# Sample tokens' block choice moved from the end of attention into the routing loop; spill results stored in the next pass

## The diff under test

Attention: the sum of the last head's keys, the sample gates, the block choice and the row indices move from the last attention iteration and the stretch behind it into routing tiles 3, 4 and 5. Only the product that spreads the sample queries stays in attention, now in iterations 9 and 10 and copied to SBUF. The eight units move from tiles 2 to 9 to tiles 7 to 12, two of them in tiles 7 and 9; values get three buffers. The loads of the residual rows move from attention to the end of it and the routing stage, in groups of four tiles with a semaphore each. The token lists are zeroed by an early DMA of their own, so that the scatters no longer wait for the 60 zeroing stores into `yrows`; the first expert's row gathers wait for those instead. Rank products move from bank 7 to bank 6.

Experts: in GpSimd's pass j the store of pass j-1 is issued, where it was that of pass j-2.

```diff
-SI = 31
-SUM_IT = {1: 3, 9: 4, 18: 5, 27: 6, 31: 7}
-AT_TILE = {t: t - 2 for t in range(2, 10)}
+SI = 3
+SUM_IT = {1: 3, 9: 4, 18: 5, 27: 6}
+AT_TILE = {7: (0, 1), 8: (2,), 9: (3, 4), 10: (5,), 11: (6,), 12: (7,)}
...
 # sync queue, end of attention
-            for h in range(7):
-                load_residual(h)
-            e.wait_ge(s_hs, 8)
+            e.wait_ge(s_2v, 3); e.wait_ge(s_kst[0], 16 * 9)
+            e.dma_start(out=convP[1], in_=cdr[1]).then_inc(s_cvl, 16)
+            e.wait_ge(s_hs, 6)
             e.dma_start(out=gbc[:], in_=g_ffn.partition_broadcast(128)).then_inc(s_gf, 16)
-            for ct in range(2):
-                e.dma_start(out=convP[ct], in_=cdr[ct]).then_inc(s_cvl, 16)
-            load_residual(7)
+            e.wait_ge(s_pv, NSTEP)
+            e.dma_start(out=convP[0], in_=cdr[0]).then_inc(s_cvl, 16)
+            for t in range(2):
+                load_residual(t)
             (two loads of w_out, each behind a cast)
+            for t in range(2, 16):
+                load_residual(t)
...
 # GpSimd, routing
+            for t in range(3):
+                scatter(t)
             e.wait_ge(s_2v, S2V_IDX)
-            for u in range(8):
-                unit_rows(u)
-                if u >= 2:
-                    scatter(u - 2)
-            for t in range(6, NT):
+            unit_rows(0); unit_rows(1)
+            for t in range(3, 6):
+                scatter(t)
+            unit_rows(2); unit_rows(3)
+            for u in range(4, 8):
+                if u < 7:
+                    scatter(u + 2)
+                unit_rows(u)
+            for t in range(9, NT):
                 scatter(t)
...
 # GpSimd, spill pass j
-                if j >= 2:
-                    spill_store(j - 2)
+                if j >= 1:
+                    spill_store(j - 1)
             expert_rows(NE - 1)
-            spill_store(NOV - 2); spill_store(NOV - 1)
+            spill_store(NOV - 1)
...
 # VectorE, end of attention
-            sample_blocks()
             e.wait_ge(s_pv, NSTEP)
             (casts of w_out)
-            sample_indices()
-            e.wait_ge(s_xr, 16 * NT)
...
 # VectorE, routing tile t
+                if t == SI:
+                    head_sum(7)
+                    sample_gates()
+                if t == SI + 1:
+                    sample_blocks()
+                if t == SI + 2:
+                    sample_indices()
+                for u in AT_TILE.get(t, ()):
+                    sample_unit(u)
```

More of the change, by code:

```diff
@@ L99 @@
 OWN = 4
-SI = 31
-SUM_TILE = {8: 0, 13: 1}; SUM_CHOICE = {2: 2}; SUM_IT = {1: 3, 9: 4, 18: 5, 27: 6, 31: 7}
-AT_TILE = {t: t - 2 for t in range(2, 10)}
+SI = 3
+SUM_TILE = {8: 0, 13: 1}; SUM_CHOICE = {2: 2}; SUM_IT = {1: 3, 9: 4, 18: 5, 27: 6}
+AT_TILE = {7: (0, 1), 8: (2,), 9: (3, 4), 10: (5,), 11: (6,), 12: (7,)}
 OB = (3, 4, 6)
@@ L231, in build_program @@
         zrow = AV(136 * KiB, [128, 512], BF16)
-        convP = [AV(o_ * KiB, [128, 2048], BF16) for o_ in (138, 142, 148, 152)]
+        convP = [AV(o_ * KiB, [128, 2048], BF16) for o_ in (132, 168, 148, 152)]
         ATT = AV(0, [128, NT, 4, 128], BF16)
@@ L255, in build_program @@
         prod = AV(158 * KiB, [128, 512], F32)
-        smallB = stack(160 * KiB, 166 * KiB)
+        smallB = stack(160 * KiB, 164 * KiB); qcs = AV(164 * KiB, [128, 512], F32)
         gate2 = smallB([128, 8], F32); gateT = smallB([8, 4, 32], F32); top8s = smallB([8, 4, 8], F32); oh = smallB([8, 4, 32], F32)
         ohp = smallB([8, 4, 32], F32); physf = smallB([8, 24], F32);
-        Ks = [AV(o_ * KiB, [128, 3, 512], F32) for o_ in (156, 168)]
-        Vs = [AV(o_ * KiB, [128, 3, 512], F32) for o_ in (162, 26)]
+        Ks = [AV(o_ * KiB, [128, 3, 512], F32) for o_ in (156, 138)]
+        Vs = [[AV(o_ * KiB, [128, 512], F32) for o_ in os_] for os_ in ((162, 164, 166), (26, 28, 30), (42, 44, 46))]
         smallC = stack(174 * KiB, 174 * KiB + 1280)
@@ L275, in build_program @@
         hnb3 = [AV((34 + 2 * i) * KiB, [128, 1024], BF16) for i in range(3)]
-        smallR = stack(40 * KiB, 46 * KiB)
+        smallR = stack(40 * KiB, 42 * KiB)
         gi8 = smallR([128, 8], U32); gif = smallR([128, 1], F32); ohg = smallR([128, 4], F32); legp = smallR([128, 8, 4], F32)
@@ L315, in build_program @@
         pTm = [bank(6 + i).bitcast(BF16).rearrange("p (a b) -> p a b", a=8) for i in range(2)]
-        s_const = sem("const_loaded"); s_wr = sem("router_weights_loaded"); s_blk = sem("kt_block_rows_loaded")
+        s_const = sem("const_loaded"); s_wr = sem("router_weights_loaded"); s_blk = sem("kt_block_rows_loaded"); s_it0 = sem("token_lists_zeroed")
         s_win = [sem("w_in_chunk_loaded%d" % i) for i in range(2)]
@@ L324, in build_program @@
         s_x = [sem("x_tile_loaded%d" % i) for i in range(2)]; s_xz = sem("x_tails_zeroed")
-        s_cs = [sem("rotation_table_loaded%d" % i) for i in range(3)]; s_q16 = sem("sample_q_rotated"); s_cvd = [sem("conv_stored%d" % i) for i in range(2)]
+        s_cs = [sem("rotation_table_loaded%d" % i) for i in range(3)]; s_cvd = [sem("conv_stored%d" % i) for i in range(2)]
         s_rt = sem("row_sqrt"); s_xn = sem("x_normed"); s_xTp = sem("x_transposed"); s_xT = sem("xT_copied")
@@ L332, in build_program @@
         s_cpd = sem("conv_prompt_stored"); s_sc = sem("state_loaded")
-        s_csv = sem("new_state")
+        s_csv = sem("sample_q_and_new_state")
         s_csd = sem("conv_sample_stored")
@@ L347, in build_program @@
         s_wst = sem("w_out_loaded"); s_woc = sem("w_out_cast"); s_gf = sem("norm_weights_loaded")
-        s_hp = sem("mix_products"); s_xr = sem("residual_loaded"); s_cvl = sem("conv_loaded")
+        s_hp = sem("mix_products"); s_xr = [sem("residual_loaded%d" % i) for i in range(4)]; s_cvl = sem("conv_loaded")
         s_hacc = sem("residual_added"); s_hn = sem("h_normed"); s_hTp = sem("h_transposed"); s_hT = sem("hT_copied")
-        s_lg = sem("router_products"); s_lr = sem("logits_read"); s_z = sem("row_areas_zeroed"); s_wrz = sem("router_pad_set")
+        s_lg = sem("router_products"); s_z = sem("row_areas_zeroed")
         s_hnb = sem("h_bf16"); s_M = sem("choice_marked"); s_rank = sem("ranks"); s_rB = sem("slots_done")
@@ L388, in sync_program @@
                 e.dma_start(out=stg[s], in_=w_in[c * 128:(c + 1) * 128, :]).then_inc(s_win[s], 16)
-            e.wait_ge(s_wrz, 3)
+            e.wait_ge(s_ms, 3)
             e.dma_start(out=wr[:, :, 0:4], in_=w_rg.rearrange("(c p) n -> p c n", p=128)).then_inc(s_wr, 16)
@@ L450, in sync_program @@
             e.dma_start(out=wstg[:, 0:3, :], in_=w_out[0:384, :].rearrange("(c p) n -> p c n", p=128)).then_inc(s_wst, 16)
[L451 to L454, removed]
+            e.wait_ge(s_xz, 2)
+            e.dma_start(out=itab.rearrange("(p k d) o -> p k (d o)", p=128, k=4),
+                        in_=zrow[:, 0:272].bitcast(I32).unsqueeze(1).to_broadcast([128, 4, 136])).then_inc(s_it0, 16)
             e.wait_ge(s_cvd[0], 16 * 8); e.wait_ge(s_cvd[1], 16 * 8)
@@ L458, in sync_program, with load_residual @@
                 e.dma_start(out=convP[ct], in_=cdr[ct]).then_inc(s_cvl, 16)
-            for h in range(7):
-                load_residual(h)
-            e.wait_ge(s_hs, 8)
+            e.wait_ge(s_2v, 3); e.wait_ge(s_kst[0], 16 * 9)
+            e.dma_start(out=convP[1], in_=cdr[1]).then_inc(s_cvl, 16)
+            e.wait_ge(s_hs, 6)
             e.dma_start(out=gbc[:], in_=g_ffn.partition_broadcast(128)).then_inc(s_gf, 16)
-            for ct in range(2):
-                e.dma_start(out=convP[ct], in_=cdr[ct]).then_inc(s_cvl, 16)
-            load_residual(7)
-            e.wait_ge(s_xz, 2)
-            e.dma_start(out=ACC[0:4, 16, :], in_=xs).then_inc(s_xr, 16)
+            e.wait_ge(s_pv, NSTEP)
+            e.dma_start(out=convP[0], in_=cdr[0]).then_inc(s_cvl, 16)
+            def load_residual(t):
+                e.dma_start(out=ACC[:, t, :], in_=xp[t * 128:(t + 1) * 128, :]).then_inc(s_xr[t // 4], 16)
+            for t in range(2):
+                load_residual(t)
             for n, cg in enumerate(((3, 4, 5), (6, 7))):
@@ L471, in sync_program @@
                             in_=w_out[cg[0] * 128:(cg[-1] + 1) * 128, :].rearrange("(c p) n -> p c n", p=128)).then_inc(s_wst, 16)
-            e.wait_ge(s_ms, 5)
+            for t in range(2, 16):
+                load_residual(t)
+            e.wait_ge(s_xz, 3)
+            e.dma_start(out=ACC[0:4, 16, :], in_=xs).then_inc(s_xr[3], 16)
             for j in range(60):
@@ L478, in sync_program @@
                             in_=zrow.bitcast(F32).unsqueeze(1).to_broadcast([128, 2, 256])).then_inc(s_z, 16)
-            e.dma_start(out=itab.rearrange("(p k d) o -> p k (d o)", p=128, k=4),
-                        in_=zrow[:, 0:272].bitcast(I32).unsqueeze(1).to_broadcast([128, 4, 136])).then_inc(s_z, 16)
             e.wait_ge(s_hp, NT); e.wait_ge(s_lg, NT); e.wait_ge(s_woc, 4)
@@ L512, in pool_program @@
```

(120 more changed lines are left out.)

## The computation

```python
h = x + concat([moba_attend(q, k, v), short_conv(...)]) @ w_out   # mix
y = h + hier_moe(rmsnorm(h))                                      # 32 experts, top 2 of one group of 8
# moba_attend of a sample token over a paged cache of 8192 keys:
means = mean(k_block)            # 32 blocks of 256 keys, per head
gate  = q . means                # -> top 3 blocks, gathered through the page table
s     = softmax(q . gathered keys * scale) @ gathered values      # plus the token's own key
# hier_moe: h = silu(x Wg) * (x Wu) * gates;  out = sum over chosen experts of h Wd
```

## Where the time went without the edit

| what | value |
|---|---|
| time, median of 3 runs | 1692.14 us (1681.44 to 1696.26) |
| profiled execution: its time, span of the core shown (core 7) | 1685.65 us, 1682.6 us |
| spans of the eight cores | 1654.2 to 1683.8 us |
| busy: PE, DVE, ACT, POOL | 56%, 42%, 36%, 38% |
| mean granted TensorE clock, by core | 0.759 to 0.768 of full |
| expert stage (slices 24 to 37 of 40, about 42 us each): busy in tenths of PE, ACT, POOL, DMA | 5 (3 in the last), 3, 4, 6 to 7 (4 in the last) |
| DMA throughput in slices 24 to 36 | 198 to 219 GB/s |
| highest DMA throughput in one slice (the 17th) | 335 GB/s |
| ScalarE copies of line 1320 (188): idle just before them | 364.5 us, of it 313.1 us ended by a DMA into `yrows` from the arena |

### Its profile

The page is one execution under the profiler, slowest core; times in us unless marked ns, Lnnn a source line. Parts: engine busy times, 40 slices in busy tenths (PEclk is TensorE's granted clock), DMA queues, the critical chain, the costliest instruction groups (busy, mean ns, idle before and its releaser), DMA issues.

```text
span 1682.6 us, 23242 instructions; the slowest of 8 cores (1654.2 to 1683.8 us)
## 1 busy us (share of the span) xinstructions
PE 937.9 (56%) x6681; PEld 585.9 (35%) x6681; DVE 708.9 (42%) x1455; ACT 609.8 (36%) x1050; POOL 634.3 (38%) x542
## 2 busy tenths in 40 slices
PE   0098998735985620777782365555555555555300
PEld 0044444433542300456562243343343333333200
DVE  1246666555866505466567222222222222222285
ACT  0055445124984510344442132333333333333332
POOL 1123333333333320234512644444444444443352
PEclk9999999855997765767685577777777777777655
DMA  6879999898888745973302586666666666766495
GB/s 194 237 186 212 196 204 207 153 156 197 176 186 153 149 74 169 335 188 102 89 32 88 171 279 198 202 217 215 207 207 212 218 215 219 219 209 203 135 324 198
DMA packets 127052, 316.56 MB, mean 188 GB/s; under 512 B 40010, under 2 KB 62310, under 8 KB 117716
## 3 DMA queue, kind: packets, MB, share of 16 engines
q0 software_dynamic: 57312, 109.24, 33.5%
q1 hardware_dynamic: 59780, 176.20, 31.0%
q10 hardware_dynamic: 9840, 29.65, 4.9%
HBM read 353.62 MB, written 80.30 MB: 258 GB/s over the span
## 4 chain that ended last, share of the span: by engine, by line
DMA 43%; issue 23%; PE 18%; DVE 7%; ACT 4%; POOL 2%; another core or an unknown queue 1%; ACTq 0%; DVEq 0%; SPq 0%; POOLq 0%
DMA arena<-ck,arena 26%; PE ps L1350 15%; DMA gbc<-ck,arena 7%; DMA yrows<-arena 5%; PE ps L1353 3%; DMA arena<-yrows,arena 2%; ACT arena L1320 2%; ACT arena L1306 1%; DVE arena L1148 1%; DMA arena<-w_out 1%; DMA arena<-w_up,arena 1%; DMA arena<-itab 1%; DVE arena L1016 1%; ACT arena L1282 1%; POOL arena L605 1%
## 5 line engine op out<-in xcount | busy, mean ns | idle before, releaser
L1350 PE MATMUL ps<-arena 128*128 128x512 bf16 (+5 forms) x4544 | 766.7, 326 | 360.9 <-ACT arena L1320 204.3
L1350 PEld LDWEIGHTS ps<-arena 128*128 128x128 bf16 (+2 forms) x4544 | 413.4, 113 | 650.6 <-issue 505.3
L533 POOL DMA_INDIRECT arena<-ck,arena x90 | 145.6, 1617 | 294.8 <-DMA arena<-ck,arena 274.4
L1139 DVE TENSOR_TENSOR arena<-ps,arena 128x384 bf16<-128x384 f32 (+1 forms) x62 | 30.6, 493 | 503.1 <-PE ps L1350 208.6
L1320 ACT ACTIVATE arena<-ps 64x512 f32<-64x512 f32 (+1 forms) x188 | 106.2, 609 | 364.5 <-DMA yrows<-arena 313.1
L1353 PE MATMUL ps<-identb,arena 128*128 128x128 bf16 (+3 forms) x1272 | 105.6, 241 | 143.0 <-DVE arena L681 62.5
L605 POOL DMA_INDIRECT arena<-w_down,arena x60 | 73.8, 1230 | 259.8 <-PE ps L1350 251.5
L1259 ACT ACTIVATE arena<-ps 128x512 bf16<-128x512 f32 (+1 forms) x320 | 141.7, 582 | 50.7 <-PE ps L1350 48.5
L1353 PEld LDWEIGHTS ps<-identb,arena 128*128 128x128 bf16 (+3 forms) x1272 | 86.8, 116 | 183.8 <-issue 168.7
L937 DVE RECIPROCAL arena<-ps 64x512 f32<-64x512 f32 x32 | 107.3, 3354 | 14.9 <-PE ps L1350 14.2
L1306 ACT ACTIVATE arena<-ps 128x1024 bf16<-128x1024 bf16 (+1 forms) x94 | 79.3, 886 | 64.3 <-PE ps L1353 58.6
(11 more groups left out here) (223 smaller groups left out, 1127.8 us busy)
## 6 DMA issues: line engine op xcount, KB each, us to landing
arena<-w_gate SPq DMA_DIRECT2D x32, 1024.0 KB
arena<-w_up SPq DMA_DIRECT2D x32, 1024.0 KB
arena<-w_down SPq DMA_DIRECT2D x32, 1024.0 KB
arena<-xp SPq DMA_DIRECT2D x32, 512.0 KB
yrows<-arena ACTq DMA_DIRECT2D x32, 512.0 KB, 2.9
yrows<-arena SPq DMA_DIRECT2D x60, 256.0 KB
arena<-w_in SPq DMA_DIRECT2D x8, 1536.0 KB, 10.4
yrows<-arena ACTq DMA_DIRECT2D x32, 256.0 KB
```

The lines of the kernel that those rows point to most:

```text
L533: e.indirect_dma_start(compute_op=ALU.add, **piece).then_inc(s_G[h % 2], 16)
L1350: return e.matmul(out, lhsT=lhsT, rhs=rhs, start=start, stop=stop)
```

## A guess before measuring

It took TensorE's wait for the spill copy and attention's wait for the last head's sum as removable, with GpSimd issue and DMA work as the next limits: 1692 - 160 - 30 = 1502 us, predicted 1500 us, range 1450 to 1565.

## Measured

The kernel now needs 1.1% less time.

The kernel after takes 1675.84 us (median of 20 runs, 1665.13 to 1691.84) against 1693.69 us before, a ratio of 0.989 with a 95% interval of 0.986 to 0.992. It is faster, but by 18 us where 190 were forecast. In some executions of these kernels, before and after alike, the cores of one die ran at a lower granted clock and took longer; the ratios, and the times of the experiments, are those of the other executions, and of the run with a quarter of the weights, which has no others, only cores 4 to 7 are read.

What follows compares the result with a forecast made beforehand.

Steps and rivals of the forecast that it cites:

- 190 were forecast: Whole kernel: 160 us off the expert stage and 30 us net off attention, from 1692 to 1502 us.
- without the 8.61 us a pass is 12.7 us long: Spill pass: with TensorE's 8.61 us standstill before the down products gone, a 21.3 us pass shrinks to 12.7 us.
- GpSimd's issue time: Expert stage: GpSimd's nine DMAs of a pass take 11.6 us, plus about 1 us of waits, close to the limit.
- the 15.5 us forecast: Spill pass after the change, with some loss to nearly full queues: 5.5 us saved over 29 passes, about 160 us.
- The forecast's own way to the other side: Weights land late with DMA near full: passes stay 21 us, routing tiles lose 50 us, 1712 us; slower chance 0.02.
- The DMA limit: Spill pass: DMA engines 6 to 7 tenths busy of 21.3 us, about 13.8 us of work, as third limit.
- the 21.3 us that the sum started from: Length of one spill pass before the change, from 1146.80 to 1168.12, used as the starting pass time.
- 30 us net: Attention and routing: mix 40 us earlier, less about 10 us in routing tiles and a few for residual loads and units.

## Afterwards

### Why the prediction was wrong

**The main cause.** The wait that went away had also held back a weight load, and without it another transfer of the same queue closes the spill pass. Before, TensorE waited 8.6 us in a pass for ScalarE's copy, which waited for the store of the spill pass before. With the store issued one pass earlier that wait is gone (ScalarE waited 313.1 us for it in all on core 7, and not once after). But the gather of the next spill pass's rows stands two places behind the store in GpSimd's in-order queue. It too is issued only after the down products have released GpSimd, and its rows are wanted by the transposes ahead of the next down products. That is a loop, in one pass of the kernel after: 6.2 us from GpSimd's release by the down products to the issue of the gather, 7.5 us until TensorE has its rows, 6.7 us to the next release. 20.9 us a pass were measured, against 20.5 before. Taking either transfer alone out of the loop gave nothing in the expert stage (passes of 20.9 us with the store early, 20.5 us with the gather early); both together gave passes of 15.9 us and 1537.1 us, 0.908 of the time before.

**The step that failed** is "without the 8.61 us a pass is 12.7 us long". It takes the wait off TensorE's line and lets the rest close up. The forecast then looked for other limits in GpSimd's issue time (11.6 us of nine DMAs) and in the DMA engines' work (13.8 us); neither asks when each transfer of the queue lands and who wants it, nor what else starts earlier once the wait is gone.

The trace of before shows that the gather would be late: in one pass on core 7 it was issued at 1163.22 us, 2.6 us behind the store, and its rows were wanted at 1172.60 us, 4.5 us after TensorE's wait for the copy ended. Take away the 8.6 us and they are wanted at 1164.0 us, 0.8 us after the issue. That nobody waited for the gather before (1.6 us in 30 passes) did not mean it had room. By how much it would be late that trace does not show: there the gather landed in a median of 3.5 us (core 0), and with 3.5 in place of 7.5 us the loop would be 16.4 us, an estimate, not far from the 15.5 us forecast. What took the rest of the gain is that the load of the expert's third weight part moved too: it was issued 8.8 us behind the gather before, and 2.4 us ahead of it after. On core 5, in two kernels that differ in the store alone, the gather lands in a median of 3.9 us with the load behind it and of 7.7 us with the load ahead.

The forecast's own way to the other side, passes that stay at 21 us because transfers land late with the DMA engines near full, comes close to what happened to the passes. It blamed the weights, though, where the late transfer was a gather of almost no rows, and it stood at a chance of 0.02, with 50 us lost in the routing stage, which lost 18.5.

**Why the landing takes 8 us.** The gather's time depends on what else moves. On core 7 it landed in a median of 8.1 us behind the full burst of the kernel after, in 3.0 us at the same place behind weight transfers of a quarter of the size (passes of 17.0 us), and in 2.1 us when it was issued in a quiet stretch of the pass. The spill transfers carry next to nothing (in one pass of the kernel after, GpSimd's queue moved 0.40 MB, and the expert's own 192 rows of 2 KB are 0.39 MB of it), and yet they land late. The Trainium skill, DMA: Bandwidth & Descriptors, section "Queues, rings and completion order", says that each DMA engine takes turns between the queues at packet granularity, and that a completion signal lands only after that engine's earlier writes, across queues. By that rule a nearly empty transfer in the middle of a burst ends late, and the traces agree in direction: 8.1 us against 3.0 and 2.1. Which of the two, the turns or the order of the completion signal, does it is not shown.

**The DMA limit** was one of the terms, and it did not act as the forecast had it: over its passes the kernel after kept the engines 0.58 busy (in the pass looked at, a full burst of 12 us and 6 us of idling), and they reached 0.90 with both transfers out of the loop. The 15.5 us forecast for a pass is close to the 15.9 us of that kernel. That is in part luck: there TensorE mostly waits for the spill's up weights, another transfer of the queue, which is no term of those 15.5 us. And the 21.3 us that the sum started from were one long pass; the median was 20.5.

**The stages before the experts came out nearly as forecast**, 30 us net: the change with the store put back was about 33 us faster than before. That too is in part luck, since two errors cancel. The mix began 67 us earlier instead of 40: not only the wait for the last head's sum went, but the sum of the seventh head also came about 20 us earlier (552.28 against 573.50 us on core 7), after the loads of the residual rows had left attention. That those loads were what slowed the cache reads was not tried. In return the routing tiles grew by 18.5 us instead of 10 and the stretch behind them by 8. VectorE's added work was sized about right (7 to 8 us more busy time in the tiles, on every core); the rest is waiting. VectorE's longest waits there on core 7 are

```profile
DVE rstd L1027 <- ACT rt L1287: 32.1, 10, 7.3
DVE arena L884 <- DMA arena<-ck,arena: 22.2, 2, 14.1
```

The first, for ScalarE's row norms, was 14.3 us before. The second is two sample units waiting for their keys, but it is no growth: before, the units waited 24.8 us for their values in the same stretch. The DMA engines, which now also bring the residual rows there, were busy 0.52 to 0.56 of the stretch before and 0.76 to 0.84 after; that this is what lengthened the tiles was not tried.

### What to carry to other kernels

When a wait goes away, ask of everything issued behind it in the same in-order queue when it lands and who wants it, and compare with the time of need in the trace of before, less the wait. Ask too which large transfers the wait had held back, and what they will then stand ahead of. Where two transfers are released by the same event and wanted at nearly the same time, take both out of the loop, or expect little from one. An indirect DMA whose rows are nearly all left out still costs its issue (1.0 us here) and still lands late behind large transfers (8.1 us).

### What was not expected of the hardware

A gather with almost no rows took 2.1 us from issue to landing when the DMA engines were quiet, and 8.1 us behind an expert's weight loads (medians), with up to 10.7 us. In one pass of the kernel after the DMA engines ran at about 400 GB/s for 12 us and then stood idle for 6 us: a mean share of 0.58 busy hid a burst that was full while it lasted.
